# The weights' remainders on GpSimd: two operations of 512 columns a chunk instead of four of 256

## The diff under test

The loop over a chunk's remainder steps by 512 columns instead of 256, in every chunk but the very first, which keeps 256. Signals stay where they were.

```diff
                 pool.wait_ge(rounded, i * RW + j + 1)
-                for at in range(0, 1024, 256):
-                    part = slice(at, at + 256)
+                wide = 256 if first and j == 0 else 512
+                for at in range(0, 1024, wide):
+                    part = slice(at, at + wide)
                     ins = nc.gpsimd.tensor_tensor(w_lo[:, j, part], raw[:, j % RR, part], w_hi[:, j, part].bitcast(F32),
                                                   ALU.subtract)
                     if first and j == 0 and at < 768:
```

## The computation

```python
def hybrid_layer(x, mem, ...):                       # first block, two layers
    h = rms_norm(x, norm_mix_g)
    proj = h @ w_in
    ...                                              # retention, pooling, neighbourhood and memory attention
    up = jnp.einsum('bsnc,ncd->bsnd', branches, w_branch)
    gates = jax.nn.sigmoid(h @ w_gate).reshape(b, s, N_BRANCH, dm)
    x = x + jnp.einsum('bsnd,bsnd->bsd', gates, up) @ w_out
    a, g = jnp.split(rms_norm(x, norm_ffn_g) @ w_ffn_in, 2, axis=-1)
    return x + (jax.nn.silu(a) * g) @ w_ffn_out

for layer in range(DEPTH):                           # second block, two layers
    x = x + mixers[layer](rms_norm_2(x, mix_norms[layer]))
    x = x + memory_cross_attention(rms_norm_2(x, xn), rms_norm_2(mem, mn), wq, wkv, wo)
    x = x + swiglu(rms_norm_2(x, fn), wg, wu, wd)
return rms_norm_2(x, final_norm)
```

## Baseline

| | |
|---|---|
| time, median of 3 runs | 2991.22 us (2991.11 to 2991.66) |
| the profiled execution's own time | 2991.18 us |
| its span in the profile | 2989.4 us |
| TensorE (PE) busy | 2940.1 us, 98% |
| VectorE (DVE) busy | 1344.2 us, 45% |
| ScalarE (ACT) busy | 680.2 us, 23% |
| GpSimd (POOL) busy | 2176.4 us, 73% |
| mean granted TensorE clock | 0.998 of full speed |
| HBM | 95 GB/s over the span |
| chain of waits that ended last | PE 89%, DVE 8%, ACT 2%, issue 1% |

### One profiled run, no edit

One profiled execution on the slowest core, in us unless ns is written; L12 is line 12 of the kernel. 1 busy time (PEld: TensorE's weight loads), 2 busy tenths in 40 slices (PEclk: granted clock), 3 DMA queues, 4 the chain that ended last, 5 costly groups with the idle time before them and its releaser, 6 DMA issues.

```text
span 2989.4 us, 43163 instructions
## 1 busy us (share of the span) xinstructions
PE 2940.1 (98%) x13960; PEld 2371.0 (79%) x13960; DVE 1344.2 (45%) x2202; ACT 680.2 (23%) x1364; POOL 2176.4 (73%) x3010
## 2 busy tenths in 40 slices
PE   8999999999999999999999999999999999999998
PEld 7768888888877688888888887788887777888886
DVE  6753243122466532552436766522237775431223
ACT  5421111010243211210102444410012333310101
POOL 8557777787875577787889665577778446787875
PEclk9999999999999999999999999999999999999999
DMA  5212223222331222322224222232222112222222
GB/s 189 77 65 92 99 92 113 94 99 99 103 135 66 70 93 99 109 99 99 95 95 144 105 85 68 71 99 92 98 99 99 64 64 85 97 94 99 98 93 92
DMA packets 80903, 285.79 MB, mean 96 GB/s; under 512 B 8720, under 2 KB 9616, under 8 KB 79472
## 3 DMA queue, kind: packets, MB, share of 16 engines
q1 hardware_dynamic: 76432, 266.65, 26.3%
q10 hardware_dynamic: 4320, 17.11, 1.6%
HBM read 279.20 MB, written 4.33 MB: 95 GB/s over the span
## 4 chain that ended last, share of the span: by engine, by line
PE 89%; DVE 8%; ACT 2%; issue 1%; DMA 0%; DVEq 0%; SPq 0%; ACTq 0%
PE pd L722 41%; PE pa L722 40%; PE pd L1015 2%; PE po L1056 1%; PE pa L777 1%; PE pa L1027 1%; DVE t L204 1%; DVE work L200 1%; ACT work L192 1%; DVE pair L204 1%; PE pd L1078 1%; DVE qk L196 1%; DVE qk L204 0%; DVE work L216 0%; PE pa L824 0%
## 5 line engine op out<-in xcount | busy, mean ns | idle before, releaser
L668 POOL TENSOR_TENSOR w_lo<-w_raw,w_hi 128x256 fp32r<-128x256 f32 x2004 | 1542.1, 801 | 41.8
L663 POOL TENSOR_SCALAR w_hi<-w_raw 128x512 fp32r<-128x512 f32 x1002 | 636.1, 654 | 744.0 <-PE pa L722 412.0
L722 PE MATMUL pa<-h_hi,w_hi 128*128 128x512 f32 (+1 forms) x1912 | 753.2, 394 | 4.8 <-DVE t L204 3.5
L722 PE MATMUL pa<-h_hi,w_lo 128*128 128x512 f32 (+1 forms) x1912 | 741.3, 388 | 0.0
L722 PE MATMUL pa<-h_lo,w_hi 128*128 128x512 f32 (+1 forms) x1912 | 741.0, 388 | 0.0
L722 PEld LDWEIGHTS pa<-h_hi,w_hi 128*128 128x128 f32 x1912 | 358.9, 188 | 105.4 <-issue 26.2
L722 PEld LDWEIGHTS pa<-h_hi,w_lo 128*128 128x128 f32 x1912 | 358.9, 188 | 74.1
L722 PEld LDWEIGHTS pa<-h_lo,w_hi 128*128 128x128 f32 x1912 | 359.3, 188 | 73.3 <-issue 2.2
L722 PE MATMUL pd<-b_hi,w_hi 128*128 128x512 f32 x992 | 389.0, 392 | 6.1 <-DVE b_lo L196 2.6
L722 PE MATMUL pd<-b_lo,w_hi 128*128 128x512 f32 x992 | 386.1, 389 | 0.0
L722 PE MATMUL pd<-b_hi,w_lo 128*128 128x512 f32 x992 | 386.1, 389 | 0.0
(11 more groups left out here) (221 smaller groups left out, 3098.5 us busy)
## 6 DMA issues: line engine op xcount, KB each, us to landing
w_raw<-in_w SPq DMA_DIRECT2D x501, 512.0 KB, 3.2
mrg<-in_nabias ACTq DMA_DIRECT2D x2, 2048.0 KB, 10.8
x_res<-in_x SPq DMA_DIRECT2D x8, 256.0 KB, 6.3
mrg<-in_mem ACTq DMA_DIRECT2D x2, 1024.0 KB, 4.8
kept_mem<-m_hi ACTq DMA_DIRECT2D x2, 1024.0 KB, 5.3
out_y<-mrg ACTq DMA_DIRECT2D x8, 256.0 KB, 2.1
mrg<-in_mem SPq DMA_DIRECT2D x1, 1024.0 KB, 8.5
vbuf<-in_count ACTq DMA_DIRECT2D x2, 512.0 KB, 3.5
```

What stands on the lines that cost most here:

```text
L663: ins = nc.gpsimd.tensor_scalar(w_hi[:, j, half], raw[:, j % RR, half], 1.0, 1.0, ALU.mult, ALU.mult)
L668: ins = nc.gpsimd.tensor_tensor(w_lo[:, j, part], raw[:, j % RR, part], w_hi[:, j, part].bitcast(F32), ALU.subtract)
L722: ins = mm(out, a, b, start=(first and k == 0 and e == 0), stop=(last and k == k_n - 1 and e == 2))
```

## Measured

Slower: a run takes 0.70% more time than it did.

| | before | after |
|---|---|---|
| time, median | 2991.44 us (2991.11 to 2991.94, 4 runs) | 3012.74 us (3011.15 to 3014.11, 4 runs) |
| ratio to before, 95% interval | | 1.0070 (1.0058 to 1.0082) |
| span of the profiled execution | 2989.4 us | 3012.3 us |
| TensorE busy | 2940.1 us | 2951.8 us |
| VectorE busy | 1344.2 us | 1388.0 us |

The kernel became slower by 21 us, 0.7%. GpSimd has less to do, VectorE has more, and TensorE ran at a lower mean clock. The chain of waits says the same: TensorE's share of it fell from 89% to 84%, VectorE's rose from 8% to 12%.

A forecast was written before the change was run, and what follows sets the result against it. TensorE was taken to bound the kernel, by the three L722 products of a chunk's tile. 2991.2 us minus at most 0.2 direct gain, plus about 1 for some VectorE waits, gave 2992 us, range 2987 to 3002.

The forecast's parts named there:

- its own strongest rival: VectorE waits for whole GpSimd instructions, twice as long; 34 TensorE waits grow 0.35 us each, 12 us; slower by over 0.2%: 0.25.
- Next to nothing waits for GpSimd: At TensorE's L722 products, one wait of 0.2 us is put down to GpSimd's remainders, bounding the direct gain.
- VectorE's operations with both operands in SBUF stretch: On VectorE, `t<-t,rx` takes 693 ns at best, 1044 in the median; read as contention with GpSimd, not proven.
- If only the overlap counts: For VectorE beside GpSimd, a longer GpSimd instruction changes little, up or down; about 1 us added for some waits.
- 34 waits: TensorE's waits for VectorE: 12 for b_lo, 8 for t, 10 for h_lo, 4 for po, 26.1 us together.
- Most of these operations are hidden behind TensorE: Most stretched VectorE operations don't delay TensorE, though it waited for some, 26.1 us together.

## Afterwards

### Why the prediction was wrong

Predicted were 2992 us, with a range of 2987 to 3002, which left out even the 3003 us of its own strongest rival; measured were 3012.74.

The main cause: a VectorE operation that reads two operands in SBUF, or scales from SBUF to SBUF, stands still until the GpSimd operation then running is over, and the remainders' operations became 1.40 us long instead of 0.80 in the mean. In a few stretches TensorE is waiting for just such operations (the remainder of the normed activations, `h_lo`; the scaling of the softmax ahead of its transposes). Its idle time between matmuls grew by 11.4 us (32.9 to 44.3), 11.0 of them in waits for VectorE, and with the longer gaps came four stretches of 3.4 to 6.8 us at 1.2 GHz, in which it fell another 7.7 us behind. Together this is 19.1 of the 22.9 us between the spans; the rest isn't assigned.

- Next to nothing waits for GpSimd, so the direct gain is at most 0.2 us. Right: TensorE's wait for a remainder at the main product line stayed one (0.2, then 1.2 us), and what GpSimd saved went into its idle time before roundings, 744.0 to 935.2 us.
- VectorE's operations with both operands in SBUF stretch, those that read a PSUM bank don't, and GpSimd is the suspect. Right, and the cause is shown: with 256 columns as with 512 the stretched operations end 544 to 545 ns behind a GpSimd operation in the median.
- If only the overlap counts, a longer instruction changes little, and about 1 us was added. This step failed: the change cost 21 us. Two readings stood side by side, shared reads or a wait for a whole operation, and the likeliest case was taken from the first with nothing to decide it. The rows of before could have: laid beside GpSimd's timeline, a stretched operation already ended 544 ns behind a GpSimd operation. The runs decided it: with one operation of 1024 columns GpSimd had 11% less remainder work than with 512 (1236 against 1384 us) and the kernel took 3038.18 us against 3012.74.
- If VectorE waits for a whole operation, 34 waits grow by 0.35 us each, which gives 3003 us. The mechanism was right, the size about half: 12 us where 21 were measured. The 0.35 us was the stretch that was there already, not what a longer hold adds: h_lo's median grew by 0.71 us. The 34 waits count most stops twice, for the weight load and for the matmul: of matmuls alone there are 15 (9.6 us), and after 18 (14.6 us). These 5.0 us are less than half of the 11.4. The sum also left out what isn't a main product: a wait ahead of transposes grew from 0.5 to 3.9 us, where several stretched operations follow each other, and one ahead of a product that sums squares from 1.0 to 3.1. And the clock wasn't in the sum.
- Most of these operations are hidden behind TensorE. Right: with 256 columns put back in only 100 of the 501 chunks, around the stretches where TensorE fell behind, the kernel took 2990.03 us, no more than before (2991.75), though h_lo's median over all was still 1346 ns, against 995 before.

The Trainium skill, "SBUF — State Buffer", section "Who interferes with whom", says that VectorE and GpSimd share a pair of SBUF ports under an exclusive lock, which one instruction holds to its end while the other "fully blocks". The traces agree: VectorE's operations end 544 and 545 ns behind the holder's end at 256 and 512 columns, and h_lo's longest takes 1149, 1333, 1786 and 2868 ns for 128, 256, 512 and 1024.

### What to carry to other kernels

An engine with idle time can still set the end by how long each of its instructions holds what another engine needs: ask for the length of one instruction as well as for the sum. Here fewer, longer instructions on GpSimd saved work there and lengthened VectorE's operations: the remainders took 1865, 1542, 1384 and 1236 us in all with 128, 256, 512 and 1024 columns, and the kernel 2993.49, 2991.75, 3012.74 and 3038.18 us. The reverse had a floor: with 128 columns TensorE waited for GpSimd itself, up to 2.9 us at a time. Where the critical path runs through VectorE in a few stretches only, the short form can be enough in those alone: 100 chunks of 501 were here (2990.03 us).

### What was not expected of the hardware

- TensorE's clock paid for a third of the loss. In the trace of after it fell to 1.2 GHz at about 33, 944, 1633 and 1729 us; in these places TensorE had just waited, or was waiting, 3.1, 3.2, 1.7 and 3.9 us for VectorE, where before it waited 1.0, 1.9, not at all and 0.5 us and the clock stayed at 2.4 GHz. These longer waits were followed by 1.4 to 3.0 us each that TensorE lost on top. The length of the wait alone doesn't tell when: with 128 columns the clock fell at 2294 us behind a wait of 1.9 us, where the kernel before waited 2.4 us in the same place and kept 2.4 GHz.
- With the remainders left out and zeros written by memsets in their place (2980.03 us), 48 two-operand VectorE operations beside a memset took 692 to 753 ns, so a GpSimd operation that reads nothing didn't hold them; VectorE's scalings from SBUF to SBUF still took up to 1649 ns, and one of 256 columns 1141 ns beside memsets alone, against a median of 355 before. The same section of the Trainium skill says that an instruction with two SBUF inputs contends with a GpSimd one that reads SBUF, "not with one that only writes it", and that `tensor_scalar` can take the whole pair; both fit these numbers.
- A remainder's length is nearly a straight line: 738 ns in the median for 256 columns and 1293 for 512, so 2.2 ns a column and some 0.18 us for the start, which gives 2.40 us for 1024 (mean measured 2.45).
